# Gated-DeltaNet decoder layer: systems and inverses turned between rows and lanes with 32x32 tile matmuls and block transposes in place of trips through memory; rest tiles and conditioning sums placed differently

**Profiler page.** How to read it: one execution, slowest core, us unless ns; L and a number is a source line. 1 busy time by engine, 2 the same in 40 slices (tenths; PEclk the granted TensorE clock), 3 DMA queues, 4 the chain that set the end, 5 groups by cost and what they waited for, 6 DMA issues and landing times.

```text
span 417.9 us, 6672 instructions; the slowest of 8 cores (412.0 to 417.9 us)
## 1 busy us (share of the span) xinstructions
PE 379.5 (91%) x2570; PEld 327.2 (78%) x2570; DVE 281.7 (67%) x597; ACT 187.5 (45%) x361; POOL 49.7 (12%) x63
## 2 busy tenths in 40 slices
PE   8659999995999999949889899899999998999992
PEld 7227777673988899938778888799899997898991
DVE  0389994889786999014766776632768766785565
ACT  2674454869601169532232322323445433443544
POOL 5200000323300009730005000000000000000000
PEclk9699999999899999997999999999999999999997
DMA  7977990060189149861998343589999999999401
GB/s 230 318 249 238 266 316 11 0 202 2 33 206 248 69 107 268 278 218 42 297 318 288 152 152 149 196 268 314 347 336 331 305 350 343 341 297 344 161 1 50
DMA packets 37025, 90.28 MB, mean 216 GB/s; under 512 B 11233, under 2 KB 16513, under 8 KB 36866
## 3 DMA queue, kind: packets, MB, share of 16 engines
q1 hardware_dynamic: 34978, 82.52, 61.2%
q10 hardware_dynamic: 2016, 7.34, 5.9%
HBM read 86.69 MB, written 3.16 MB: 215 GB/s over the span
## 4 chain that ended last, share of the span: by engine, by line
PE 51%; DVE 21%; DMA 21%; ACT 4%; issue 2%; SPq 1%; ACTq 0%; POOL 0%; DVEq 0%; POOLq 0%
PE ps L1729 12%; DMA ada_gate<-ada_in 8%; DVE ada_late L1001 7%; DMA inv_rows<-inv_dram 6%; PE ps L1621 3%; PE ps L1411 3%; PE ps L1412 3%; PE ps L1420 3%; DVE sub_tmp L1174 3%; DVE inv_lanes L1178 3%; DMA kk_dram<-lt 3%; PE ps L1662 2%; DMA dec<-grid_dram 2%; PE ps L1385 2%; DVE lt L1135 2%; PE ps L1391 2%
## 5 line engine op out<-in xcount | busy, mean ns | idle before, releaser
L1729 PEld LDWEIGHTS ps<-h,ring 128*128 128x128 f32 x704 | 82.3, 190 | 4.2 <-issue 1.6
L1729 PE MATMUL ps<-h,ring 128*128 128x130 f32 x704 | 83.6, 275 | 0.9 <-DVE h L1294 0.9
L1515 PE MATMUL ps<-h_ext,rest_raw 128*128 128x130 f32 (+2 forms) x320 | 41.2, 279 | 0.0
L1515 PEld LDWEIGHTS ps<-h_ext,rest_raw 128*128 128x128 f32 x320 | 38.0, 190 | 0.7 <-ACT ac L836 0.2
L1313 DVE TENSOR_TENSOR down_lo<-ring,down_hi 128x1024 fp32r<-128x1024 f32 x22 | 26.9, 1223 | 8.2 <-ACT down_hi L965 8.2
L1001 DVE SCALAR_TENSOR_TENSOR ada_late<-ada_late,c_act 128x1024 f32<-128x1024 f32 x24 | 28.0, 1211 | 0.0
L1391 PE MATMUL ps<-h_hi,wv_hi 128*128 128x512 f32 x64 | 25.9, 405 | 0.0
L1395 PE MATMUL ps<-h_hi,wv_lo 128*128 128x512 f32 x64 | 24.9, 390 | 0.0
L1392 PE MATMUL ps<-h_lo,wv_hi 128*128 128x512 f32 x64 | 24.9, 389 | 0.0
L965 ACT ACTIVATE down_hi<-ring 128x1024 fp32r<-128x1024 f32 x22 | 22.9, 1042 | 0.0
L1391 PE MATMUL ps<-down_hi,act_hi 128*128 128x512 f32 x44 | 19.1, 434 | 3.2 <-ACT act_hi L976 3.2
(11 more groups left out here) (275 smaller groups left out, 814.6 us busy)
## 6 DMA issues: line engine op xcount, KB each, us to landing
ring<-wbig_in SPq DMA_DIRECT2D x74, 512.0 KB, 13.1
ada_late<-ada_in SPq DMA_DIRECT2D x24, 512.0 KB, 6.6
ada_early<-ada_in SPq DMA_DIRECT2D x16, 512.0 KB, 5.8
rest_raw<-wrest_in ACTq DMA_DIRECT2D x14, 512.0 KB, 7.5
x_t<-x_in SPq DMA_DIRECT2D x8, 512.0 KB, 8.9
ada_gate<-ada_in SPq DMA_DIRECT2D x8, 512.0 KB, 11.0
rest_raw<-wrest_in SPq DMA_DIRECT2D x6, 512.0 KB, 9.3
wv_raw<-wv_in SPq DMA_DIRECT2D x4, 512.0 KB, 9.5
```

The costliest lines, as they stand in the source:

```text
L1515: mm = pe.matmul(bank(rest_bank(i))[:, lo:EXT], rest_raw[REST_SLOT[i]][:, k, :], h_ext[:, k, lo:EXT], start=(k == 0), stop=(k == KT - 1))
L1729: mm = pe.matmul(dst[:, 0:OUT], w[:, k, :], h2[:, k, :], start=(k == 0), stop=(k == KT - 1))
```

**Old kernel.**

| what | value |
|---|---|
| time, median of 3 runs (lowest to highest) | 434.17 us (430.64 to 445.55) |
| span of the profiled execution, slowest core (all cores) | 417.9 us (412.0 to 417.9) |
| busy: PE / DVE / ACT / POOL | 379.5 / 281.7 / 187.5 / 49.7 us |
| 118 to 149 us (values, lane inversion): PE / DVE busy | 31.0 / 24.6 of 31 us |
| 149 to 189 us (to the first new values): PE / DVE / ACT busy | 33.4 / 19.8 / 27.8 of 40 us |
| 189 to 273 us (chain): PE / DVE busy | 77.7 / 56.5 of 84 us |
| 293 to 418 us (MLP): PE busy, DMA share | 113.6 of 125 us, 0.81 |
| mean granted TensorE clock, all cores | 0.960 to 0.973 |

**Reference program.**

```python
h = rmsnorm(x, norm1_w) * (1 + sc1) + sh1          # sh, sc, gt = c_act @ ada_w + ada_b (6 x 1024)
a_b, a_c, a_x, qkv, z, beta_logit, alpha = split(h @ w_in)
ya = rmsnorm_groups(a_b * causal_dwconv3(a_c * a_x))
q, k, v = split(silu(causal_dwconv4(qkv)))          # 4 heads of 128
g = -exp(a_log) * softplus(alpha + dt_bias); beta = sigmoid(beta_logit)
# gated delta rule, in chunks: per chunk a unit lower-triangular system
lower = strict(k_beta @ k.T * decay)
u, w = solve(I + lower, [v*beta, k_beta*exp(g)])
for chunk in chunks:
    v_new = u - w @ state
    o = q_dec @ state + intra @ v_new
    state = state * chunk_decay + k_dec.T @ v_new
yb = rmsnorm(o) * silu(z)
x = x + gt1 * (concat(ya, yb) @ w_out)
h = rmsnorm(x) * (1 + sc2) + sh2
gate, up = split(causal_dwconv3(h @ w_up))
return rmsnorm(x + gt2 * ((silu(gate) * up) @ w_down))
```

**Patch.** The systems of all heads are moved by 16 matmuls with a 32x32 piece of the identity, each into one quarter of the partitions (256 columns), then by one block transpose of VectorE to lanes; the inverses go back by a block transpose, 16 such matmuls and one copy of ScalarE. The DRAM buffers and their transfers go. The kg exponentials move ahead of the value taps on ScalarE, the kg products to GpSimd; the keys are turned through one PSUM bank in place of two. 8 rest tiles stand before the chain and 12 in it (3, 2, 3, then one each in halves); one conditioning sum stands ahead of the new values and two behind the state (before: 3 or 4 behind the state), four before the chain.

```diff
         + [("ab", j) for j in range(AT)] + [("z", j) for j in range(NH)])
-REST_SLOTS = 6
-REST_BEFORE = 12
-REST_SLOT = [i % REST_SLOTS for i in range(REST_BEFORE)] + [0, 1, 2, 3, 4, 0, 1, 2]
-ADA_MAIN = [4, 4, 3, 3, 4, 3, 3]
+REST_SLOTS = 5
+REST_BEFORE = 8
+REST_SLOT = [i % REST_SLOTS for i in range(len(REST))]
+REST_FIRST = [[8], [11], [13], [], [], [], []]
+REST_SECOND = [[9, 10], [12], [14, 15], [], [], [], []]
+REST_HALVES = [None, None, None, 16, 17, 18, 19]
+ADA_BEFORE = 4
+ADA_FIRST_GAP = [1] * 7
+ADA_SECOND_GAP = [2, 2, 2, 2, 2, 2, 1]
...
-        rest_raw = [sb(f"rest_raw{n}", kib, [KT, P]) for n, kib in enumerate((193, 197, 201, 189, 164, 135))]
...
         lower_lanes = sb("lower_lanes", 131, [1, SUB, SUB])
...
+        sub_tmp = sb("sub_tmp", 168, [1, SUB * SUB // 4])
+        turned_lanes = sb("turned_lanes", 135, [NB, TT, SUB])
...
-                sp.wait_ge(s.lt_ready, i + 1)
-                sp.dma_start(kk_dram[KO[i], :, 0:P * P].rearrange("n (r c) -> r n c", c=P),
-                             lt[:, KO[i], :, :]).then_inc(s.system_out[i], 16)
-
-            def systems_in(i):
-                sp.wait_ge(s.system_out[i], s.system_base + 16)
-                blocks = kk_dram[KO[i]].rearrange("n (b e) -> (n b) e", e=SUB * P + SUB)
-                sp.dma_start(lower_lanes[KO[i] * SUB:(KO[i] + 1) * SUB, 0, :, :],
-                             blocks[:, 0:SUB * P].rearrange("l (r c) -> l r c", c=P)[:, :, 0:SUB]).then_inc(s.kk_in, 16)
-
-            sp.wait_ge(s.v_mm, 1)
-            systems_out(0)
-            for i in range(1, NH):
-                systems_out(i)
...
             sp.wait_ge(s.k_norm, NH)
             sp.wait_ge(s.wk_lo, KT)
             for i in range(REST_SLOTS):
-                if i == 5:
-                    sp.wait_ge(s.v_mm, 2)
                 load_rest(sp, i)
 
-            sp.wait_ge(s.inverse_step, N_LANE)
-            for hd in range(NH):
-                sp.dma_start(inv_dram[:, hd].rearrange("n b r c -> n b (r c)"),
-                             inv_lanes[hd * SUB:(hd + 1) * SUB, 0].rearrange("p r c -> p (r c)")).then_inc(s.inv_out, 16)
-            sp.wait_ge(s.inv_out, 16 * NH)
-            rows = inv_dram.rearrange("n h b c i -> (b c) n h i")
-            sp.dma_start(inv_rows[:, 0:1, :, :], rows[:, 0:1, :, :]).then_inc(s.inv_first_in, 16)
-            sp.dma_start(inv_rows[:, 1:TT, :, :], rows[:, 1:TT, :, :]).then_inc(s.inv_in, 16)
             for i in range(ADA_DVE, ADA_GT2):
...
 
+            pool.wait_ge(s.k_norm, NH)
+            for hd in range(NH):
+                pool.wait_ge(s.egb, 2 + hd + 1)
+                pool.tensor_tensor(kg[:, hd, :, :].rearrange("p t n -> p (t n)"),
+                                   kg[:, hd, :, :].rearrange("p t n -> p (t n)"), k_t[:, hd, :],
+                                   ALU.mult).then_inc(s.kg_ready, 1)
 
...
                 by_head = lt[:, KO[i], :, :].rearrange("p t n -> p (t n)")
                 act.activation(by_head, by_head, ACT.Exp).then_inc(s.decay_exp, 1)
+            act.wait_ge(s.gate_bc_in, 16)
+            act.wait_ge(s.ba_mm, 2)
+            act.activation(egb_ext[:, :, 0:2], dec[:, :, TT - 2, P - 2:P], ACT.Exp).then_inc(s.egb, 1)
+            act.activation(egb_ext[:, :, 2:OUT], dec[:, :, TT - 1, :], ACT.Exp).then_inc(s.egb, 1)
+            act.wait_ge(s.egb, 2)
+            for hd in range(NH):
+                act.activation(kg[:, hd, :, :], dec[:, hd, :, :], ACT.Exp).then_inc(s.egb, 1)
...
-
-            act.wait_ge(s.consts, 2)
-            for i in range(REST_BEFORE):
-                rest_take(i)
...
 
-            turned(0)
+            act.wait_ge(s.consts, 2)
+            spread(0)
             spread(1)
+            for i in range(REST_BEFORE):
+                rest_take(i)
+                if i >= 1:
+                    key_turned(i - 1)
+                if i == 1:
+                    turned(0)
+                if i in V_SILU_AT:
+                    v_silu(1 + V_SILU_AT.index(i))
...
             act.preload_act_table_set(LN_EXP)
-            rest_take(REST_BEFORE)
             for n in range(TT):
                 act.wait_ge(s.r_mm, n + 1)
...
+                for i in REST_FIRST[n]:
+                    rest_take(i)
                 turned(n + 1)
...
+            dve.wait_ge(s.lanes, 1)
             dve.memset(inv_lanes[:, :, :, :].rearrange("p m r c -> p m (r c)")[:, :, ::SUB + 1],
-                       1.0).then_inc(s.lane_zero, 1)
-            dve.wait_ge(s.kk_in, 16 * NH)
-            dve.wait_ge(s.lane_zero, 2)
+                       1.0).then_inc(s.lanes, 1)
+            dve.wait_ge(s.lanes_moved, 1)
+            dve.transpose(lower_lanes[:, 0, :, :].rearrange("p r c -> p c r"),
+                          ps[:, 4:8, 0:TT * SUB].rearrange("p b (n c) -> p c n b", c=SUB)).then_inc(s.lanes, 1)
+            dve.wait_ge(s.lanes, LANES_IN)
             for j in range(SUB - 1):
                 rows, cols_ = SUB - 1 - j, j + 1
...
                 dve.wait_ge(s.inverse_step, 2 * j + 1)
                 dve.tensor_tensor(below, below, tmp, ALU.subtract).then_inc(s.inverse_step, 1)
+            dve.wait_ge(s.inverse_step, N_LANE)
+            dve.wait_ge(s.v_mm, 2)
+            dve.transpose(turned_lanes[:, :, :, :].rearrange("p b n i -> p i n b"),
+                          inv_lanes[:, 0, :, :].rearrange("p a i -> p i a")).then_inc(s.inverse_step, 1)
             v_conv(1)
             v_conv(2)
-            v_conv(3)
 
             def second_halves(ap, b):
                 return ap.rearrange("p h (a t n) -> p t (h a) n", t=2, n=b)[:, 1, :, :]
...
-            dve.wait_ge(s.egb, 6)
-            for hd in range(2, NH):
-                dve.tensor_tensor(kg[:, hd, :, :].rearrange("p t n -> p (t n)"),
-                                  kg[:, hd, :, :].rearrange("p t n -> p (t n)"), k_t[:, hd, :],
-                                  ALU.mult).then_inc(s.kg_ready, 1)
             merge_p(0, 0)
+            v_conv(3)
             merge_t(0, 0)
+            for i in range(ADA_BEFORE):
+                ada_sum(ADA_DVE + i)
+            late = ADA_DVE + ADA_BEFORE
             for n in range(TT):
                 merge_p(n, 1)
                 merge_t(n, 1)
+                if n + 1 < TT:
+                    for i in range(ADA_FIRST_GAP[n]):
...
                 dve.wait_ge(s.v_new_mm, n + 1)
                 dve.tensor_tensor(vn[:, :, :], bank(7, 1, P),
                                   neg_beta[:, n, :].unsqueeze(2).to_broadcast([P, NH, P]),
...
                                                        op0=ALU.mult, op1=ALU.add)
...
+                                                       op0=ALU.mult, op1=ALU.mult)
+                    ins.then_inc(s.ya_ready, 1)
+                for i in range(ADA_SECOND_GAP[n]):
+                    ada_sum(late + i)
...
+            value_half(1, 0, 0, KT // 2)
+
+            def quarter(n):
+                return slice(n * SUB, (n + 1) * SUB)
+
+            pe.wait_ge(s.lt_ready, NH)
+            for b in range(NB):
+                for hd in range(NH):
+                    mm = pe.matmul(ps[quarter(hd), 4 + b, 0:TT * SUB], ident[quarter(b), quarter(b)],
+                                   lt[quarter(b), hd, :, quarter(b)], start=True, stop=True)
+            mm.then_inc(s.lanes_moved, 1)
+            value_half(1, 0, KT // 2, KT)
             value_half(1, 1)
             for j in (2, 3):
                 value_half(j, 0)
                 value_half(j, 1)
 
+            pe.wait_ge(s.v_conv, 3)
+            pe.wait_ge(s.inverse_step, N_LANE + 1)
+            for pair in range(2):
+                if pair:
+                    pe.wait_ge(s.rows_moved, 1)
+                for hd in (2 * pair, 2 * pair + 1):
+                    for b in range(NB):
+                        mm = pe.matmul(ps[quarter(b), hd % 2, pair * TT * SUB:(pair + 1) * TT * SUB],
+                                       ident[quarter(hd), quarter(hd)],
+                                       turned_lanes[quarter(hd), b, :, :].rearrange("p t n -> p (t n)"),
+                                       start=True, stop=True)
+                mm.then_inc(s.rows_moved, 1)
+
             def rest_tile(i):
 
                 if i == 0:
-                    pe.wait_ge(s.v_conv, 3)
+                    pe.wait_ge(s.inverse_rows, 1)
                     pe.wait_ge(s.h_masked, 1)
+                elif i == 1:
+                    pe.wait_ge(s.v_conv, 6)
                 rest_part(i, 0)
                 rest_part(i, 1)
 
             def rest_part(i, part):
                 if part == 0:
-                    if i == REST_BEFORE:
-                        pe.wait_ge(s.rest_taken, REST_BEFORE)
...
+                else:
+                    pe.wait_ge(s.kd_ready, n)
                 for hd in range(NH):
-                    mm = pe.transpose(bank(KT_BANK[n % 2], 1, P)[:, hd, :], k_t[:, hd, n * P:(n + 1) * P], ident[:, :])
```

(118 more changed lines are left out.)

41 lines of the change are left out of this document (2 added, 39 removed).

**Predicted.** It took the way to the first new values (lanes, inverses, ScalarE behind) and then VectorE's four sums per chunk as the bounds. Savings of 3 + 4.5, some 8 us off 434.2, gave 426.5 us, range 419 to 434.

**After the run.** The edit cost 3.3% of the run time.

With the change the kernel took 446.50 us (median of 4 runs, 445.18 to 447.49), beside the kernel before at 439.69 us in the same set; the ratio is 1.0334 with a 95% interval of 1.0229 to 1.0439. It is slower. (This ratio and its interval leave out slow runs, those in which one die was over 1% longer than the other or the time over 1.5% above the fastest.)

A forecast was written before the change was run, and what follows sets the result against it.

The forecast's parts named there:

- the MLP keeps its length: Behind the chain over the chunks: no change in time, since TensorE is nearly full there and the ring waits for the same events.
- way to the other side: Strongest counter-case: small matmuls don't overlap weight loads, 6 us per turn; one key bank alternates engines; four extra tiles cost fully; 437 us.
- The transport: Before the chain: first new values near 186 us instead of 188.8, 3 us earlier, most of the 23.5 us transfer having been hidden.
- 158.5: Before the first new values: ScalarE has copied the moved inverses by this time in us; TensorE moves them until 157.
- the forecast of 186 us: First new values near this time, after rest tiles, key turnings, SiLUs and a table load keep ScalarE busy until about 185.
- The sixteen tile matmuls: Moving the systems or inverses on TensorE: about 0.23 us each, 3.7 us for 16, estimated from 128-column float32 matmuls.
- The chain: From first to last new values: 4.5 us shorter than 84.1 us, TensorE becoming the limit with two sums behind the state.
- The last four: Last four of seven steps between chunks: about 10.3 us each, 41 us in all instead of 47.
- The extra rest tiles: First three steps between chunks, with three, two and two and a half tiles: 38.5 us in all instead of 37.2.
- 7.7 us of chain work a chunk: TensorE's assumed own work per chunk between new values, to which each rest tile adds 1.9 us.
- its third step: Third step between chunks: 13.5 us, listed with two and a half rest tiles.
- the two terms together: 3 us up to the first new values plus 4.5 us between first and last new values, some 8 us off 434.2.

**Why the prediction was wrong.**

**The main cause.** The change made the kernel slower because TensorE's granted clock fell from 1.00 to 0.81 of full speed for long stretches on almost every core, in the MLP as well, which the change doesn't touch. On the slowest core of the profile the chain took 94.8 us instead of 84.1 and an MLP step 5.84 us instead of 4.97. Run in turn with the kernel before on one chip, 27 of 32 core pairs lost the clock with the change and 2 of 44 without it, 434.3 us against 421.9. With only two things taken back, the crowded rest tiles in the chain (three, two and three in its first three gaps; now one tile a gap again, 13 ahead of it) and the early loads of the first five rest tiles, but with the transport by tile matmuls, the early kg work and the split sums kept, 2 of 40 pairs lost it, and the kernel took 418.5 us, 0.9937 times the kernel before (0.9907 to 0.9967).

**The step that failed.** The prediction, some 8 us off 434.2, reckoned every duration at the full clock and said that the MLP keeps its length. It took a fuller TensorE for pure gain and put the clock at nothing. What the runs showed in its place: on the slowest core 10.6 us more in the chain and 14.9 us more from the start of the MLP on, both at a granted clock of 0.81. Its way to the other side (dear tile matmuls, a single key bank, extra tiles paid in full, 437 us) was none of what happened. Its starting point was no clean one either: the kernel before took 434.2 us where its profiled execution spans 417.9, and 420.5 to 423.4 us (medians) on three other chips, in runs of which most kept the clock.

**Where the clock fell.** At two places. First at 111 to 117 us, 4 to 8 us after TensorE had come back from half speed, when the change has the rest-tile loads (DMA share 1.0), ScalarE's exponentials and GpSimd's products all beside the key and value products. With the loads alone held back, and with the exponentials and GpSimd's products alone put later, a pair still fell there in the profile, so neither is needed by itself. Then, on 24 of the 30 cores that were at 1.00 there in the profiles, at 192 to 204 us, just after two rest tiles had run back to back behind the first state. The DMA share was 1.0 beside these tiles in most kernels, but it isn't needed: with the conditioning sums put back behind the state it was 0.04 and 0.22 on two cores while the tiles ran, and both fell. With one tile a gap the DMA share was 0.9 to 1.0, TensorE 98 to 100% busy, and none of 14 cores fell there. After a fall the clock stayed at 0.81 for 160 us or so (113.5 to 275, 193 to 353 us), on two pairs for 218 and 248 us, which is why the price is paid in stages far from the cause. Holding back the loads alone left 14 of 16 pairs losing the clock, since the chain's place remained; thinning out the chain alone left 7 of 24, and the one pair of these in its profile fell at the first place. One pair also fell at 36 us (and again at the second place, once its clock had come back), and two pairs that had fallen early fell again at 315 us, where the code is the old one, so the two places are the frequent ones, not the only ones. The slowest core of the changed kernel, from which the steps above are taken, is of such a pair: its 14.9 us from the MLP on come from the fall at 315 us, and why it fell there isn't known.

By the Trainium skill, page "TensorE: Matmul & The Clock Gate", Part 1 ("Seeing it yourself"), a peak-current limit takes a whole die to 13/16 of the clock, 1.95 GHz, once three of its cores run dense matmuls. The traces agree with the level (0.81). They differ in the extent: in one profile of the changed kernel cores 0 and 1 never went to 0.81 while 2 and 3 of the same die fell at 113 us, and the kernel before, with TensorE busy 91% on its slowest core, kept the clock in 42 of 44 pairs. That it is a limit on current is the page's word; the runs show only the clock and what ran beside its fall.

**The transport, right in size, in part by luck.** I had expected the first new values 3 us earlier. At the full clock they came at 182.0 to 184.3 us (mean of six cores 183.5) against 184.6 to 188.8 before (mean of eight 186.8): 3.3 us earlier. But the way there was off: the inverses were rows at 153.6 to 155.3 us, not at 158.5, the work behind them took 28.4 to 29.0 us, not 27.5, and the forecast of 186 us had started from the slowest core's 188.8. The sixteen tile matmuls, estimated at 3.7 us, took 0.71 and 1.44 us: each pass lasts 0.37 to 0.40 us, and the 32 passes of the first move start within 0.34 us, so passes on different 32x32 tiles overlap. The estimate also took a pass for a product; a rest tile shows 16 passes for its eight products, and without overlap the same rows give 7.5 us for sixteen products of 256 columns. The Trainium skill, page "TensorE: Matmul & The Clock Gate", Part 3 (Packing small matmuls), says that matmuls on distinct row groups run concurrently, and the trace agrees. The block transpose of 128x1024 elements cost VectorE 2.05 us, twice a copy of the same size on ScalarE (1.02 us).

**The chain, over-sized.** I had expected 4.5 us from it at the full clock. It gave about 1: 83.2 us from the first to the last new values, by the start of their matmuls, instead of 84.0 on the slowest core before (84.4 as the mean of its eight cores). Timeline of TensorE in the changed kernel, core 0, which kept the clock throughout:

```profile
181.99 1.16 PE L1662 MATMUL ps<-rr,um 128*128 128x128 f32 x8 [0.90 <-ACT rr L877]
```
```profile
265.20 1.05 PE L1662 MATMUL ps<-rr,um 128*128 128x128 f32 x8
```

Step by step it took 14.0, 12.4, 13.4, 9.9, 11.2, 10.3 and 12.0 us, before 13.8, 11.6, 11.8, 11.0, 11.7, 10.4 and 13.6 on the slowest core. The last four gained 3.3 us, not 6: the shortest of them, 9.9 and 10.3 us, are about the 10.3 that I had reckoned for TensorE's own work, but the other two stayed above 11. The extra rest tiles took back 2.6 us in the first three, not 1.3. The sum had used 7.7 us of chain work a chunk, which no row shows; with one tile of 1.9 us it gives 9.6, not the 10.3 that I wrote, and its third step, named two and a half tiles, was reckoned as the three that the kernel has. So even at the full clock the two terms together were worth about 4 us at the last new values, and about 3 us of the span (411.5 us against 414.6 as means of the cores that kept the clock), not 7.5. With the conditioning sums put back behind the state, such cores spanned 414.6 us: the gain hangs on the split sums, and the transport alone shows none in the span.

**What stays open.** What the loads and the kg work each add at the first place: with the loads alone held back, and with the kg work alone put later, one of four profiled pairs still fell there, with both none, but each of these is one profile; with the tiles thinned out the kg work was never moved. Which property of the two tiles back to back matters: with one tile computed three times in a row in the kernel before 10 of 40 pairs lost the clock, not nearly all, so something else of the changed kernel has its share. It may be the waits of TensorE ahead of the chain, where its clock was at half speed on five of eight cores in that kernel's profile; this isn't shown. Thinning out the chain also moved five tiles ahead of it and let it start about 9 us later. And the changed kernel itself was not run on the chip of the thinned kernels; the comparison between them goes through the kernel before, which kept the clock in 42 of 44, 25 of 28 and 74 of 76 pairs on the three chips.

**What to carry to other kernels.**

Read the granted clock of every core before any duration: if it fell in a stretch that the change doesn't touch, the duration rows of the changed part explain little. When all cores run near full TensorE use, be wary of a change that gathers its dense matmuls, or puts a burst of loads or work on every other engine beside them. Here it helped to spread the fillers one to a gap and to hold the loads back; either alone left 7 of 24 and 14 of 16 pairs losing the clock. And a wait taken from the engine that bounds a gap is worth only the distance to the next engine's own work in that gap.

**What the hardware showed that I had not expected.**

The clock falls and returns by pairs of cores: a mean of 0.969 or more on cores 0 and 1, 0.90 to 0.91 on the others in one run. Two cores of a pair fell within 0.3 us of each other in all profiles, each counted from its own first instruction. A core that lost the clock spanned 430.6 us on average with the change, one that kept it 411.5: 19 us, far more than the 3 us that the change was worth at the full clock. And 32 passes of 32x32 tile matmuls with 256 columns fit in 0.71 us on the timeline.
